# A tenth place for expert weights, filled during the mixer, and router weights issued by SyncE

**Profile.** The page is one execution under the profiler, slowest core; times in us unless marked ns, Lnnn a source line. Parts: engine busy times, 40 slices in busy tenths (PEclk is TensorE's granted clock), DMA queues, the critical chain, the costliest instruction groups (busy, mean ns, idle before and its releaser), DMA issues.

```text
span 1417.1 us, 26997 instructions
## 1 busy us (share of the span) xinstructions
PE 1171.5 (83%) x11345; PEld 742.7 (52%) x11345; DVE 518.9 (37%) x1185; ACT 346.6 (24%) x980; POOL 13.4 (1%) x21
## 2 busy tenths in 40 slices
PE   7999999897776776767799999998976876777765
PEld 6788886444333433434387888854433433334332
DVE  3563443553232232322345535346332232322323
ACT  2346630121111111111125467011111111111111
POOL 1000000000000000000010000000000000000000
PEclk9999999999999998999999999999999999999987
DMA  9823364699999999999993233558999999999995
GB/s 297 293 90 120 120 237 178 268 427 423 425 427 424 428 427 425 426 424 425 413 356 108 102 144 131 218 231 339 424 427 424 429 424 426 427 425 429 422 425 210
DMA packets 66741, 468.19 MB, mean 330 GB/s; under 512 B 4888, under 2 KB 9200, under 8 KB 33904
## 3 DMA queue, kind: packets, MB, share of 16 engines
q1 hardware_dynamic: 65408, 466.29, 80.7%
q0 software_dynamic: 464, 0.82, 0.2%
q10 hardware_dynamic: 800, 0.07, 0.0%
HBM read 466.12 MB, written 1.05 MB: 330 GB/s over the span
## 4 chain that ended last, share of the span: by engine, by line
PE 56%; DMA 22%; DVE 10%; issue 9%; ACT 3%; SPq 0%; ACTq 0%; DVEq 0%
DMA late<-in_w_expert_up 16%; PE score L727 15%; PE unit L519 13%; PE unit L516 7%; DMA ring<-in_w_expert_gate 5%; PE turn L749 5%; DVE yaT L1678 5%; PE out L670 2%; PE unit L670 2%; PE turn L741 1%; PE score L599 1%; DVE ft L1680 1%; DVE yaT L1679 1%; PE score L654 1%; PE unit L642 1%
## 5 line engine op out<-in xcount | busy, mean ns | idle before, releaser
L727 PE MATMUL score<-ring,qT 128*32 128x256 f32 x2816 | 195.8, 439 | 103.6 <-issue 101.0
L1677 DVE TENSOR_SCALAR yaT<-yaT 64x256 f32<-64x256 f32 x64 | 18.2, 285 | 527.5 <-ACT qT L1154 527.5
L727 PEld LDWEIGHTS score<-ring,qT 128*32 128x32 f32 x2816 | 113.5, 126 | 183.6 <-issue 151.4
L519 PE MATMUL unit<-hT,ring 128*128 128x256 f32 x896 | 199.0, 380 | 0.0
L519 PEld LDWEIGHTS unit<-hT,ring 128*128 128x128 f32 x896 | 168.2, 190 | 24.8 <-issue 3.0
L727 PE MATMUL score<-late,qT 128*32 128x256 f32 x1280 | 94.3, 458 | 54.6 <-issue 29.8
L711 PE MATMUL score<-x,ft 128*32 128x256 f32 x1024 | 130.0, 636 | 0.9 <-issue 0.5
L1153 ACT ACTIVATE yaT<-score 64x256 f32<-64x256 f32 x64 | 24.1, 377 | 427.0 <-PE score L727 427.0
L1678 DVE RECIPROCAL yaT<-yaT 64x256 f32<-64x256 f32 x64 | 111.7, 1745 | 2.2
L727 PEld LDWEIGHTS score<-late,qT 128*32 128x32 f32 x1280 | 53.1, 130 | 95.0 <-issue 81.0
L749 PE MATMUL turn<-ring,ft 128*32 128x256 f32 x1408 | 86.3, 382 | 9.4 <-issue 3.7
(11 more groups left out here) (238 smaller groups left out, 1339.6 us busy)
## 6 DMA issues: line engine op xcount, KB each, us to landing
ring<-in_w_expert_gate SPq DMA_DIRECT2D x44, 2048.0 KB, 33.8
ring<-in_w_expert_up SPq DMA_DIRECT2D x44, 2048.0 KB, 38.3
ring<-in_w_expert_down SPq DMA_DIRECT2D x42, 2048.0 KB, 37.1
late<-in_w_expert_gate SPq DMA_DIRECT2D x20, 2048.0 KB, 33.5
late<-in_w_expert_up SPq DMA_DIRECT2D x20, 2048.0 KB, 38.0
gate<-in_w_expert_down SPq DMA_DIRECT2D x20, 2048.0 KB, 36.7
ring<-in_w_in SPq DMA_DIRECT2D x19, 2048.0 KB, 18.9
ring<-in_w_out SPq DMA_DIRECT2D x4, 2048.0 KB, 7.7
```

The lines of the kernel that those rows point to most:

```text
L519: m = pe.matmul(b[:, 256 * a:256 * a + 256], w[:, c, c0 + P * a:c0 + P * a + P], h[:, c, :], start=(c == 0), stop=(c == KC - 1))
L727: m = pe.matmul(part(HB, b)[32 * q:32 * q + 32, :], hs[:, b, c % 2, c // 2, :], (wg, wu)[q // 2][:, c, 256 * (q % 2):256 * (q % 2) + 256], ...
```

**Starting point.**

| quantity | value |
|---|---|
| time, median of 3 runs | 1419.62 us (1419.58 to 1419.9) |
| profiled execution, own time | 1418.95 us |
| its span in the trace | 1417.1 us |
| TensorE matmul busy | 1171.5 us (83%) |
| VectorE busy | 518.9 us (37%) |
| ScalarE busy | 346.6 us (24%) |
| GpSimd busy | 13.4 us (1%) |
| moved by DMA | 468.19 MB, mean 330 GB/s |
| chain that ended last | PE 56%, DMA 22%, DVE 10%, issue 9%, ACT 3% |

**Reference program.**

```python
for l in range(DEPTH):                       # DEPTH = 2
    h = _rmsnorm(x, attn_norm_g[l])
    x = x + _mixer(h, w_in[l], ...)          # projection 1024 x 5376, window attention, gated recurrence, w_out
    h = _rmsnorm(x, ffn_norm_g[l])
    y = _hier_moe(h, w_rg, b_rg, w_re, b_re, w_gate, w_up, w_down)
    x = x + y
return _rmsnorm(x, final_norm_g)
# in _hier_moe: group router (4), expert router (8 in the group), top 2, then per expert
#   (silu(hb @ w_gate[e]) * (hb @ w_up[e])) @ w_down[e]     # 1024x512, 1024x512, 512x1024
```

**Patch.** The memory set aside for dynamic transfers goes from its default of 16 KB to 2 KB. A new tile `ahead` of 16 KB per partition is added, with a semaphore of its own. In each layer SyncE loads the gate matrix of expert 3 into it, behind the sixth w_in piece. Where that gate matrix was loaded before (the place that expert 0's gate frees), expert 6's gate now goes; from expert 7 on all is placed and ordered as before. SyncE also issues the five small router transfers, behind the seventh w_in piece; GpSimd no longer does. Expert 3's gate product on TensorE reads `ahead`, so experts 0 to 7 are straight code and the loop covers 18 experts.

```diff
-FIRST_E, LAST_E, STEP_E = 2, 6, 6
+FIRST_E, LAST_E, STEP_E = 8, 6, 6
+AHEAD_E = 3
...
+        ahead = sb("ahead", [P, SLOT_W])
+        ahead_gate = ahead[:, :].rearrange("p (c f) -> p c f", c=KC)
...
+            def router_in(l):
+
+                if l > 0:
+                    wait(sp, "logit_mm", l - 1, NT)
+                for i, src in enumerate([t["w_router_group"][l].rearrange("(c p) g -> p c g", p=P)] +
+                                        [t["w_router_expert"][l, g].rearrange("(c p) e -> p c e", p=P)
+                                         for g in range(GROUPS)]):
+                    a = 0 if i == 0 else GROUPS + EPG * (i - 1)
+                    n = GROUPS if i == 0 else EPG
+                    sp.dma_start(wr[:, :, a:a + n], src).then_inc(s_wr, 16)
...
                     load(l, i, dst, src[:, :, 512 * i:512 * i + n])
+                    if i == RING - 1:
+                        if l > 0:
+                            wait(sp, "gu_mm", l - 1, AHEAD_E + 1)
+                        sp.dma_start(ahead_gate, list(expert_loads(l, AHEAD_E, 0))[0][2]).then_inc(s_ahead, 16)
+                    if i == RING:
+                        router_in(l)
...
+                def part_in(e, g, k):
+                    _, d, src = list(expert_loads(l, e, 3 * third_of(l, g)))[k]
+                    wait(sp, "down_mm" if k == 2 else "gu_mm", l, e - 2)
+                    sp.dma_start(d, src).then_inc(landed[3 * third_of(l, g) + k], 16)
...
-                with sp.Fori(0, (NE - 5) // 3) as i:
+                part_in(AHEAD_E, 0, 1)
+                _, d, src = list(expert_loads(l, AHEAD_E + 3, 3 * third_of(l, 0)))[0]
+                wait(sp, "gu_mm", l, 1)
+                sp.dma_start(d, src).then_inc(landed[3 * third_of(l, 0)], 16)
+                part_in(AHEAD_E, 0, 2)
+                for e in range(AHEAD_E + 1, AHEAD_E + 3):
+                    expert_in(e, e % 3)
+                part_in(AHEAD_E + 3, 0, 1)
+                part_in(AHEAD_E + 3, 0, 2)
+                for e in range(AHEAD_E + 4, AHEAD_E + 6):
+                    expert_in(e, e % 3)
+                with sp.Fori(2, (NE - 5) // 3) as i:
                     for g in range(3):
                         expert_in(i * 3 + 3 + g, g)
...
-            def gate_up(b, s0):
+            def gate_up(b, s0, at_ahead=False):
 
-                wg, wu = slot3(s0, KC, FE), slot3(s0 + 1, KC, FE)
+                wg, wu = ahead_gate if at_ahead else slot3(s0, KC, FE), slot3(s0 + 1, KC, FE)
...
+                at_ahead = isinstance(e, int) and e == AHEAD_E
                 for k in range(2):
-                    pe.wait_ge(landed[s0 + k], counts[k])
+                    if k == 0 and at_ahead:
+                        pe.wait_ge(s_ahead, (l + 1) * 16)
+                    else:
+                        pe.wait_ge(landed[s0 + k], counts[k])
...
-                    expert(l, e, 0, e, e, first=(e == 0), second=(e == 1))
+                    expert(l, e, e // 3, e % 3, e % 2, first=(e == 0), second=(e == 1))
...
-                wait(pool, "unit_mm", l, 1)
-                for i, src in enumerate([t["w_router_group"][l].rearrange("(c p) g -> p c g", p=P)] +
...
-                    pool.dma_start(wr[:, :, a:a + n], src).then_inc(s_wr, 16)
...
-    nc = _bacc.Bacc("TRN2", target_bir_lowering=False, num_devices=1)
+    nc = _bacc.Bacc("TRN2", target_bir_lowering=False, num_devices=1, dynamic_dma_scratch_size=2048)
```

More of the change, by code:

```diff
@@ L60 @@
 assert OVER_E % 2 == 0 and NE - LAST_E <= OVER_E < NE - 2
-assert MIX_LOADS % RING == 3 and RING == 2 * 3 and NE % 3 == 2 and FIRST_E + LAST_E + STEP_E * LOOPS_E == NE
+assert MIX_LOADS % RING == 3 and RING == 2 * 3 and NE % 3 == 2 and AHEAD_E == DEPTH_E and FIRST_E + LAST_E + STEP_E * LOOPS_E == NE
 CONST = {}
@@ L91, in loads_before @@
 def loads_before(l, s):
-    return sum(mixer_loads(k, s) + sum(third_of(k, e % 3) == s // 3 for e in range(NE)) for k in range(l))
+    return sum(mixer_loads(k, s) + sum(third_of(k, e % 3) == s // 3 for e in range(NE)) - (s == 3 * third_of(k, 0))
+               for k in range(l))
 def constants():
@@ L278, in layers_program @@
         landed = [sem(f"landed{i}") for i in range(3 * DEPTH_E)]
-        s_half = sem("landed_last_half")
+        s_half, s_ahead = sem("landed_last_half"), sem("landed_ahead_gate")
         s_const, s_wr, s_fin, s_out = (sem(n) for n in ("const_in", "router_in", "final_in", "out_done"))
@@ L296, in layers_program @@
                        ("ya_in", 4), ("unit_done", 4), ("f_in", 4), ("b_in", 4), ("kend_in", 1), ("ek_in", 16),
-                       ("qe_sub", 2), ("qe_in", 2), ("at_in", 8), ("osum_out", 2), ("y_ready", 2), ("yT_in", 2),
+                       ("qe_sub", 2), ("qe_in", 2), ("at_in", 8), ("y_ready", 2), ("yT_in", 2),
                        ("merged_in", 4), ("x_mixed", 3), ("x_done", 4), ("gsub", 2), ("e2sub", 2), ("mask_in", 2), ("wr_in", 1), ("sel_first", 1),
@@ L767, in loaded @@
                 s0 = 3 * third_of(l, g)
-                return s0, [(third + loads_before(l, s) + mixer_loads(l, s) + 1) * 16 for s in range(s0, s0 + 3)]
+                fewer = [1 if k == 0 and g == 0 and not (isinstance(third, int) and third < 2) else 0 for k in range(3)]
+                return s0, [(third + (loads_before(l, s0 + k) + mixer_loads(l, s0 + k) + 1 - fewer[k])) * 16 for k in range(3)]
             def overflow(l):
@@ L808, in expert @@
                     wait(pe, "hid_in", l, e - 1)
-                inc(gate_up(b, s0), "gu_mm")
+                inc(gate_up(b, s0, at_ahead), "gu_mm")
                 wait(pe, "selw_in", l, e + 1)
```

**Effect.** About level: a run takes 0.29% less time than it did.

The changed kernel takes 1413.97 us (median of 10 runs, 1411.73 to 1415.99), beside 1419.28 us for the kernel before. The ratio is 0.9971 with a 95% interval of 0.9963 to 0.9979: faster by 0.29%, or 4.1 us of 1419.28 (3.0 to 5.3). The forecast was 9.84 us. The ratio is taken from fast runs, without the one execution of the kernel before that took 2706.83 us. The two medians lie further apart, by 5.3 us; the text goes by the ratio.

What follows compares the result with a forecast made beforehand. The prediction took the DMA to bound the kernel in the expert stages. One load less per layer, 2 x 4.92 = 9.84 us, with no added cost expected, gave 1419.6 - 9.8 = 1409.8 us, range 1406.5 to 1413.5.

Steps and rivals of the forecast that it cites:

- An expert stage lasts as long as its queue of 2048 KB loads: In the expert stages: DMA share 1.01 and 1.00 at 425 and 423 GB/s, so the load queue sets their length.
- One load's price: In the expert stages: each 2048 KB load takes 4.92 us; one load less per layer saves 2 x 4.92 = 9.84 us.
- The queue stays full from the same moment: At each expert stage's start: the seventh expert's gate is issued instead of the fourth's, with later prefetch depth unchanged.
- Router pieces and the extra load in SyncE's queue: In the mixer: projection load about 5 us later, no cost expected; rival 10 us a layer, 1430 us; slower 0.05.
- Moving TensorE's code from loop to straight line should be hidden by its idle quarter: In the expert stages: TensorE is busy for 316 of 420 us, so the straight code should add no time.

**Why the prediction was wrong.**

The main cause of the outcome: the load taken out of each saturated expert stage is worth about what was forecast, and about half of it is given back because the changed code of TensorE is fetched over the same DMA engines while they are saturated. With the tenth place used by an expert whose code was straight already, and so with no change to how TensorE's code lies, the kernel took 1409.02 us beside 1417.18 (ratio 0.994, 8.5 us less, 5.7 to 11.2). With the straight code alone and the old nine places it took 1421.92 us beside 1417.18 (ratio 1.0033, 4.7 us more, 3.0 to 6.4). The two add up to 3.8 us less, and the whole change measured 4.1 us less (ratio 0.9971, 3.0 to 5.3). With these intervals the sum is good to some 3 us, so the agreement to 0.3 us is partly luck.

Point by point:

- "An expert stage lasts as long as its queue of 2048 KB loads": right. The DMA share is 1.00 over both stages after the change too. But the queue's end is that of its slowest DMA engine, and a mean share over 16 engines doesn't show that one.
- One load's price, 4.92 us per layer: right within the noise. Near the end of the first stage the first of the 16 engines was 3.5 us earlier than before, from a start 1.36 us later, together 4.9 us. The kernel with the tenth place and no new straight code gained 8.5 us (5.7 to 11.2) against 9.84.
- "The queue stays full from the same moment", and the nine old places are used as before: right, up to the clock. The changed kernel's profile began the first stage 1.36 us late, as TensorE ran its first product at a granted clock of 0.72. The related kernels ran it at full clock, but the one with the tenth place and no new straight code had such a product in the second layer (5.28 us instead of 3.66). A kernel without the tenth place also had such a fall of the clock in its second mixer, so it doesn't need the tenth place; how often it comes isn't shown.
- Router pieces and the extra load in SyncE's queue cost nothing: borne out as far as tested. In the first layer the five router transfers held SyncE's queue for 19.7 us (36.50 to 56.24 us), while the mixer stretch from 45 to 132 us kept TensorE busy for 85.84 us as before, and the tenth place with these transfers still gained 8.5 us. Neither they nor the smaller memory for dynamic transfers (2 KB) were run alone.
- "Moving TensorE's code from loop to straight line should be hidden by its idle quarter": this step failed. TensorE's idle time is the wrong place to look. The code travels as 16 KB packets on the DMA engines that carry the weights, 85 packets instead of 54. Each one takes about 1.1 us of an engine that has no idle time to catch up in. Between 360 and 620 us there were 23 packets where there had been none, and the gap between the first and the last of a load's 16 engines grew from 2.7 to 8.8 us over the stage, beside 2.5 to 4.0 before. The growth beyond before is 4.8 us in the first layer and 1.6 in the second (5.6 against 4.0), and every load is usable only when its last engine is done (TensorE started within 0.1 us of the last). With this growth as a term, the sum would have been 9.84 - 4.8 - 1.6 = 3.4 us less instead of 9.84, next to the 4.1 measured.

Most of the 31 extra packets aren't the straight code itself. In the first layer the loop of six experts, for which the kernel before fetched nothing from its second turn on, was fetched again in every turn. Moving the loops alone, by waits that are always met in front of them (82 instructions in the first layer, 174 in the second), ended that. The packets fell from 85 to 68, the lag at the first stage's end from 8.8 to 5.4 us, and the ratio to the kernel before from 0.9971 to 0.9943, that is 4.0 us, with intervals that just touch. The Trainium skill, "Runtime: NRT & Kernel Launch", section "Instruction fetch mechanics", gives TensorE's buffer as 128 KiB, filled in blocks of 16 KiB or 256 instructions by the sequencer's own DMA queue. The trace agrees with the packets (16,384 bytes each); the buffer's size no run here shows. The loop has about 1,725 instructions as counted in the built program; one turn of it shows 1,618 matmuls and weight loads in the trace of the kernel before. By that page this would be 6.7 blocks out of 8, an estimate.

What stays open is which position makes a loop be fetched anew. By that count, which no trace shows, the changed kernel's first loop begins 0.73 of a block into its block. Putting the first loop of the kernel before at 0.73 too didn't make it be fetched anew (55 packets on the instruction queue against 54). In that run the waits also stopped the DMA, and the kernel took 1431.19 us beside 1417.18, so its time says nothing about fetches. That the loop's place decides rests on two observations. The moved loops of the changed kernel weren't fetched after their first turn; the waits that moved them also brought a pause of 8.09 us in front of the first loop, but only once and not in the turns that follow. And the changed kernel's own second layer has the same loop at another place, without such waits, and fetched nothing for it after its first turn (no packet from 1129.5 to 1320.0 us). The rule by which the place decides isn't shown.

**What to carry to other kernels.**

In a stage where the DMA is saturated, count what else rides on the DMA engines, code first: compare the packets of the instruction queue before and after, and see that a loop of several blocks stops being fetched after its first turn. Here unrolling six more experts moved the loop behind them to where it is fetched every time. And read a bulk load by its slowest engine, since the mean DMA share stayed at 1.00 here while one half of the engines fell 7.1 to 8.8 us behind the first. If a new place for weights can be given to a part of the code that is straight anyway, it costs no code at all: here that was worth about 4.4 us beside the change as made (0.994 against 0.9971).

**What the runs showed of the hardware.**

- A loop of about 1,725 instructions by count ran on TensorE with no code fetched for 280 us (346.6 to 627.0 us). After a move of the code by the unrolling in front of it, 23 packets of 16 KB came between 360 and 620 us.
- While code was fetched, the DMA engines drifted apart: in the first layer eight of the 16 ended 7.1 to 8.8 us behind the first, the other eight within 1.1 us of it. That the fetches fall on one half of the engines is inferred from this; the trace doesn't name the engine of a packet. The lag grew by 5.4 us from 350 to 650 us, and once grown it shrank by no more than 0.3 us in the saturated stages.
- Waits that are always met aren't free. 174 instructions of them came with gaps of 18.10 and 18.15 us on TensorE, and 82 with gaps of 8.09 and 8.15 us, about 0.1 us each. In front of the loop of the kernel before (174 in the first layer, 82 in the second), where the DMA engines ran dry in the first layer's gap (0.06 busy), they cost 0.99% of the kernel's time (0.66% to 1.33%). In front of the changed kernel's loop (82 in the first layer, 174 in the second), the DMA engines stayed full through both gaps (a share of 1.02), and they cost nothing that shows against the gain.
